# Attention: VectorE takes the next item's reciprocal ahead of the copy of this item's transposes

## Chip, cores and metric

The kernel runs on one core of one Trainium2 chip. The metric is the device time of one execution in microseconds (us); lower is better. All times in this document are device times or lie inside the span of one profiled execution.

## What is computed

The reference is one layer of a hybrid decoder. A prompt of 1024 tokens goes through an mLSTM branch and, in parallel, through an attention branch; eight decoding samples go with it. Both branches are merged by gates, projected, and followed by a feed-forward part. The change touches the attention of the prompt alone, which for each block of 128 queries is this (cut):

```python
def nsa_attend(q, q_pos, kc, vc, k_blk, v_blk, k_win, v_win, win_pos, gates):
    p_c = masked_softmax(einsum('btghd,bjgd->btghj', qg, kc), valid_c)        # 32 compressed keys
    o_c = einsum('btghj,bjgd->btghd', p_c, vc)
    ...                                                                       # here all 16 blocks are selected
    p_s = masked_softmax(einsum('btghd,btgnd->btghn', qg, ks), kpos <= q_pos) # all keys up to the query
    o_s = einsum('btghn,btgnd->btghd', p_s, vs)
    p_w = masked_softmax(einsum('btghd,blgd->btghl', qg, k_win), valid_w)     # the last 512 keys
    o_w = einsum('btghl,blgd->btghd', p_w, v_win)
    return g[..., 0:1] * o_c + g[..., 1:2] * o_s + g[..., 2:3] * o_w
```

There are eight heads of 64 and two groups of keys and values. The order of instructions changes, no value does.

## The kernel before

The program is written out by hand: each engine has its own list of instructions, and semaphores between the lists are the only synchronisation. Nothing reorders an engine's list. The attention of the prompt takes the time from about 488 to 859 us of the span.

**Items.** The list `items` has 132 entries, four head pairs `j` of 33. The first entry of a pair (`k is None`) does the softmax over the compressed keys for both heads and all eight query tiles. The others are one query tile `i` (0 to 7), one kind and one head `e`: kind 0 is the window (at most five blocks of 128 keys; two masks when `i` is 4 or more), kind 1 all keys so far (`i + 1` blocks). So the width of an item grows from one block to eight within each head pair, and drops to one again at the next. Below, "item n" is the n-th entry.

**One item through the engines.** TensorE multiplies queries and keys into PSUM (`att_S`, L2159; two PSUM places, by the parity of the item). VectorE adds the mask (L1531, and L1533 for the second one) and takes the negative row maximum (`att_max`, L1537). ScalarE takes the exponential and, with an accumulator that it reads out in an instruction of its own, the row sum (`att_exp`, L1051). VectorE takes the reciprocal of the sum (`att_rec`, L1557). GpSimd multiplies the row by it and by the gate (L894). TensorE transposes the result block by block into PSUM banks A and B (`att_T`, L2176). VectorE copies what lies in bank A to SBUF, ScalarE what lies in bank B (`take_T`, both at L527). TensorE multiplies by the values for both heads at once (`att_PV`, L2198, with L2193 for the compressed part). An item of up to four blocks uses one bank alone: in the trace head 0 goes through VectorE's copy and head 1 through ScalarE's. From five blocks on every item has a copy of four blocks or less on each of the two engines. For the first entry of a pair `att_rec` is `cmp_scale` (L1545 to L1549, five instructions), its transposes are at L2173 and its copies at L522. Between two pairs the queries of the next pair are transposed (L2137) and copied with a scale (L1560 on VectorE, L1059 on ScalarE).

**What sets the order.** In step n of the loop TensorE does the transposes of n, the scores of n+2, and, after a head 1, the values of the pair that ended with n-1. VectorE does, in step n before the change, the copy of n, the reciprocal of n+1, and mask and maximum of n+2:

```python
for n, (j, k, e) in enumerate(items):
    take_T(dve, nc.vector.tensor_copy, n, 0)
    if n + 1 < NI:
        att_rec(n + 1)
    if n + 2 < NI:
        ...
        att_max(n + 2)
```

The reciprocal waits for ScalarE's exponential of n+1 (`s_exp`), the copy for TensorE's transposes of n (`s_pt`), the mask for the scores of n+2 (`s_S`). On TensorE the transposes of an item wait until the earlier contents of their bank are copied (`s_ev`) and until GpSimd has scaled the item (`s_scaled`); the values wait for the copies.

Of the kernel before, what the change touches and what calls it, by code (L numbers as in the profile page):

```python
# [120 lines left out]
def build(nc, t, outs):  # L121
# [3 lines left out]
    with ExitStack() as ctx:  # L125
# [147 lines left out]
        def unit_at(t):  # L273

            return t - (t + PAIR - 1) // PAIR
# [27 lines left out]
        def pv_before(j, k):  # L303
            return j * 2 * NT + k
# [68 lines left out]
        def mg_landed(load):  # L373
# [8 lines left out]

        slots[1].append(("arena", 35808))
        rw_raw = [[room(x, D) for _, x in slots[0]],
                  [hT[:, :, :].rearrange("p a b -> p (a b)")[:, x:x + D] for _, x in slots[1][:4]] + [room(slots[1][4][1], D)]]
        rw_lo = [[fr(f"rw_lo{r}{j}", w, x, D) for j, (w, x) in enumerate(slots[r])] for r in range(2)]
        rw_hi = [[fr(f"rw_hi{r}{j}", w, x + D, D) for j, (w, x) in enumerate(slots[r])] for r in range(2)]
# [116 lines left out]
        def take_q(eng, copy, j, bank):  # L504

            eng.wait_ge(s_pt[bank], fills_Q[j][bank][1] + 1)
            for e in range(2):
                for half in range(2):
                    ins = copy(qT_[e][half * HD:(half + 1) * HD, bank * 512:(bank + 1) * 512], ps[e * HD:(e + 1) * HD, 4 + bank, :])
            ins.then_inc(s_ev[bank], 1)  # L510

        def take_T(eng, copy, t, bank):

            j, k, e = items[t]
            for b, blocks, turn in fills_T[t][0]:
                if b != bank:
                    continue
                eng.wait_ge(s_pt[b], turn + 1)
                if k is None:
                    if j:  # L520
                        eng.wait_ge(s_pv, pv_before(j - 1, 2 * NT - 2) + 1)
                    copy(pcT[b], ps[0:2 * NCMP, 4 + b, :]).then_inc(s_ev[b], 1)  # L522
                else:
                    u = unit_at(t)
                    if u >= 3:
                        eng.wait_ge(s_pv, (u - 3) // 2 + 1)
                    copy(ptbuf[u % 3][:, blocks[0] * P:(blocks[-1] + 1) * P], ps[:, 4 + b, 0:len(blocks) * P]).then_inc(s_ev[b], 1)  # L527
# [7 lines left out]
        def _(sp):  # L535
# [147 lines left out]
            def load_merge(load):  # L683
                w, (landed, _) = mg_weights(load), mg_landed(load)
                cols = slice((load % KD) * P, (load % KD + 1) * P)
                if load == 2:
                    sp.wait_ge(landed, 64)
                if load >= 3:
                    sp.wait_ge(*mg_done(load - 2))
                for dst, src in zip(w, (w_in[:, :, C_GA:C_GB], w_in[:, :, C_GB:D_IN], wpa, wpb)):  # L690
                    sp.dma_start(dst, src[:, :, cols]).then_inc(landed, 16)
# [542 lines left out]
        def _(dve):  # L1234
# [86 lines left out]
            for u in range(NA):  # L1321
                j, n = u // 10, A_SEQ[u % 10]
# [216 lines left out]
            def cmp_scale(t):  # L1539

                j = items[t][0]
                dve.wait_ge(s_exp, t + 1)
                flat = csum.rearrange("p i e -> p (i e)")
                p3 = pc.rearrange("p i e c -> p (i e) c")
                step(nc.vector.tensor_reduce(flat, p3, AX.X, ALU.add))  # L1545
                step(nc.vector.reciprocal(flat, flat))
                step(nc.vector.tensor_tensor(csum, csum, gts[:, :, 6 * j:6 * j + 6:3], ALU.mult))
                step(nc.vector.tensor_scalar(csum[:, 0, :], csum[:, 0, :], cst("cmp_one")[:, 0:1], None, ALU.mult))
                nc.vector.tensor_tensor(p3, p3, flat.unsqueeze(2).to_broadcast([P, 2 * NT, NCMP]), ALU.mult).then_inc(s_cscaled, 1)  # L1549

            def att_rec(t):
                if items[t][1] is None:
                    cmp_scale(t)
                    return
                u = unit_at(t)
                dve.wait_ge(s_exp, t + 1)
                nc.vector.reciprocal(rec[:, u % 4:u % 4 + 1], rsum[:, u % 4:u % 4 + 1]).then_inc(s_rec, 1)  # L1557
# [6 lines left out]
            att_max(1)  # L1564
            att_rec(0)
            for n, (j, k, e) in enumerate(items):
                take_T(dve, nc.vector.tensor_copy, n, 0)
                if n + 1 < NI:
                    att_rec(n + 1)
                if n + 2 < NI:  # L1570
                    if items[n + 2][1] is None:
                        take_q(dve, scaled_q, j + 1, 0)
                    att_max(n + 2)
# [904 lines left out]
```

## Time and profile before

| what | value |
|---|---|
| median of 3 runs | 2216.45 us (2211.65 to 2219.78) |
| profiled execution, its own time | 2207.16 us |
| its span, first to last instruction | 2205.1 us |
| mean granted TensorE clock, share of full | 0.964 |
| PE, DVE, ACT, POOL busy in the span | 94%, 35%, 22%, 18% |
| attention of the prompt, 487.87 to 858.71 us | 370.84 us |
| busy in it: PE, DVE, ACT, POOL | 305.26, 237.06, 148.43, 101.03 us |
| head pairs in it (from the scores of the first entry) | 89.93, 94.13, 92.05, 94.73 us |

PE is TensorE's matmuls, DVE VectorE, ACT ScalarE, POOL GpSimd. A matmul's end is modelled, so TensorE's busy time is above what it needs. What is done beside TensorE in other stages (before 488 and after 859 us) isn't touched.

### The profile page before, as it was taken

To read this page: it belongs to the slowest core of one execution; us is meant where nothing else is said; L and a number is where in the kernel's file an instruction comes from. 1 tells how busy PE (TensorE), PEld (TensorE's weight loads), DVE (VectorE), ACT (ScalarE), POOL (GpSimd) and SP (SyncE) were. 2 spreads that over 40 slices of the span, in tenths; PEclk is the share of its full clock that TensorE was granted. 3 is DMA by queue.
4 is the path that set the end of the run, shared out by engine and by line. 5 is a ranking of instruction groups with operands and counts; after the bars stand their busy time and mean duration, and the time that the engine had idled before them with its cause. 6 is when DMAs were issued, how large, how long until landed. Compare 5 with 4: busy or idle time off the path is not lost.

```text
span 2205.1 us, 28146 instructions
## 1 busy us (share of the span) xinstructions
PE 2072.5 (94%) x11199; PEld 1595.1 (72%) x11199; DVE 774.1 (35%) x1449; ACT 477.8 (22%) x878; POOL 392.8 (18%) x447
## 2 busy tenths in 40 slices
PE   4999999988888888999999998899999999999998
PEld 2555677765555555666676676699999999978875
DVE  3111234476565665411201226611111111144344
ACT  4000000134343433111200115511111111123232
POOL 0000021213232222211000015300000000045553
PEclk9999999997797989999989999999999999999999
DMA  9342000004000003553333434421112121144453
GB/s 361 106 146 102 20 20 20 20 31 130 1 1 1 1 1 92 141 143 104 86 86 87 114 105 162 135 58 45 51 39 58 39 58 39 38 164 152 162 183 106
DMA packets 179146, 188.01 MB, mean 85 GB/s; under 512 B 9957, under 2 KB 149325, under 8 KB 178574
## 3 DMA queue, kind: packets, MB, share of 16 engines
q1 hardware_dynamic: 179022, 186.26, 27.0%
q8 instruction: 89, 1.46, 0.3%
q14 instruction: 35, 0.29, 0.0%
HBM read 173.89 MB, written 16.53 MB: 86 GB/s over the span
## 4 chain that ended last, share of the span: by engine, by line
PE 85%; DVE 6%; DMA 2%; POOL 2%; issue 2%; ACT 2%; SPq 0%; ACTq 0%; POOLq 0%; DVEq 0%
PE ps L2405 22%; PE ps L2322 16%; PE ps L1961 14%; PE ps L2359 4%; PE ps L2357 4%; PE ps L2358 4%; PE ps L2176 3%; PE ps L2198 3%; PE ps L2159 2%; POOL arena L894 2%; DMA arena<-in_w_ada 1%; DVE arena L527 1%; PE ps L1911 1%; PE ps L2256 1%; PE ps L2300 1%
## 5 line engine op out<-in xcount | busy, mean ns | idle before, releaser
L2405 PE MATMUL ps<-h_hi,wup_hi 128*128 128x344 f32 x1056 | 338.9, 321 | 6.1 <-issue 4.2
L2405 PE MATMUL ps<-h_lo,wup_hi 128*128 128x344 f32 x1056 | 339.5, 322 | 0.0
L2405 PE MATMUL ps<-h_hi,wup_lo 128*128 128x344 f32 x1056 | 339.3, 321 | 0.0
L1961 PE MATMUL ps<-arena,hT 128*128 128x386 f32 (+2 forms) x1152 | 322.3, 435 | 5.7 <-DVEq L1308 4.8
L1961 PEld LDWEIGHTS ps<-arena,hT 128*128 128x128 f32 x1152 | 215.7, 191 | 102.1 <-issue 17.5
L925 POOL CAST ra_hi<-arena 128x384 fp32r<-128x384 f32 (+1 forms) x90 | 51.3, 570 | 905.5 <-PE ps L2405 464.6
L2322 PE MATMUL ps<-hT,arena 128*128 128x344 f32 x704 | 211.9, 460 | 0.0
L2405 PEld LDWEIGHTS ps<-h_hi,wup_hi 128*128 128x128 f32 x1056 | 199.7, 189 | 6.9 <-issue 6.1
L2405 PEld LDWEIGHTS ps<-h_lo,wup_hi 128*128 128x128 f32 x1056 | 199.5, 189 | 0.0
L2405 PEld LDWEIGHTS ps<-h_hi,wup_lo 128*128 128x128 f32 x1056 | 199.4, 189 | 0.0
L2357 PE MATMUL ps<-rw_hi,ra_hi 128*128 128x512 f32 x480 | 190.3, 396 | 8.9 <-DVE arena L1742 7.1
L2359 PE MATMUL ps<-rw_lo,ra_hi 128*128 128x512 f32 x480 | 189.4, 395 | 0.0
L2358 PE MATMUL ps<-rw_hi,ra_lo 128*128 128x512 f32 x480 | 188.3, 392 | 0.0
L2322 PEld LDWEIGHTS ps<-hT,arena 128*128 128x128 f32 x704 | 134.3, 192 | 70.6 <-issue 4.9
L894 POOL TENSOR_SCALAR arena<-arena 128x640 f32<-128x640 f32 (+7 forms) x128 | 100.0, 781 | 265.5 <-DVE arena L1557 265.5
L1703 DVE TENSOR_TENSOR rw_lo<-hT,rw_hi 128x1024 fp32r<-128x1024 f32 x65 | 90.4, 1395 | 141.8 <-ACT rw_hi L1111 141.8
L2176 PE MATMUL ps<-const,arena 128*128 128x128 f32 x528 | 96.4, 311 | 45.3 <-POOL arena L894 44.9
L1051 ACT ACTIVATE arena<-ps,arena 128x640 f32<-128x640 f32 (+7 forms) x128 | 89.8, 701 | 178.1 <-DVE arena L1537 171.5
L931 POOL TENSOR_TENSOR ra_lo<-arena,ra_hi 128x384 fp32r<-128x384 f32 (+1 forms) x90 | 125.7, 1397 | 4.8
L2176 PEld LDWEIGHTS ps<-const,arena 128*128 128x128 f32 x528 | 61.6, 152 | 89.4 <-POOL arena L894 78.5
L2322 PE MATMUL ps<-arena 128*128 128x344 f32 x384 | 121.0, 470 | 0.1
L1314 DVE TENSOR_TENSOR arena<-ps,arena 128x386 f32<-128x386 f32 (+2 forms) x72 | 35.1, 487 | 228.8 <-PE ps L1961 228.6
(405 smaller groups left out, 2466.5 us busy)
## 6 DMA issues: line engine op xcount, KB each, us to landing
hT<-in_w_down SPq DMA_DIRECT2D x65, 512.0 KB, 3.2
arena<-in_w_ada SPq DMA_DIRECT2D x12, 2048.0 KB, 10.6
arena<-in_w_up SPq DMA_DIRECT2D x44, 512.0 KB, 4.3
arena<-in_w_in SPq DMA_DIRECT2D x30, 512.0 KB, 5.3
arena<-in_w_out SPq DMA_DIRECT2D x24, 512.0 KB, 3.8
arena<-in_cache_cmp_kv SPq DMA_DIRECT2D x64, 128.0 KB, 2.1
arena<-in_cache_slc_kv SPq DMA_DIRECT2D x128, 64.0 KB, 1.8
arena<-in_w_in SPq DMA_DIRECT2D x4, 1544.0 KB, 11.9
```

Source lines behind the costliest of these rows:

```text
L894: nc.gpsimd.tensor_scalar(pbuf[u % 3][:, 0:nb * P], pbuf[u % 3][:, 0:nb * P], rec[:, u % 4:u % 4 + 1], gts[:, i, col:col + 1], ALU.mult, A ...
L931: nc.gpsimd.tensor_tensor(lo[:, 0:n], src[:, k, cols], hi[:, 0:n], ALU.subtract).then_inc(s_ra, 1)
L1051: nc.scalar.activation(pbuf[u % 3][:, 0:n], sp_[:, 512 - n // 2:512 + n // 2], ACT.Exp, bias=nmx[:, u % 4:u % 4 + 1], accum_out=rsum[:, u ...
L1703: nc.vector.tensor_tensor(rw_lo[rnd][at][:, :], rw_raw[rnd][at], rw_hi[rnd][at][:, :], ALU.subtract).then_inc(s_rlo, 1)
L1961: ins = nc.tensor.matmul(ps[:, bank, 0:width], hT[:, k, n * P:(n + 1) * P], w[:, k, 0:width], start=(k == 0), stop=(k == KD - 1))
L2176: ins = nc.tensor.transpose(ps[:, 4 + b, x * P:(x + 1) * P], pbuf[unit_at(t) % 3][:, o * P:(o + 1) * P], ident)
L2198: ins = nc.tensor.matmul(out[e], Pm[:, lo + o, vlo:vlo + HD], ptbuf[(u - 1 + e) % 3][:, o * P:(o + 1) * P], start=False, stop=(kind == 1 a ...
L2322: ins = nc.tensor.matmul(ps[:, bank, 0:TG], w[:, k, :], src[:, k, q * TG:(q + 1) * TG], start=(k == 0), stop=(k == kn - 1))
L2357: nc.tensor.matmul(out, ra_hi[rnd][a][:, rows], rw_hi[rnd][w][:, cols], start=first, stop=False)
L2358: nc.tensor.matmul(out, ra_lo[rnd][a][:, rows], rw_hi[rnd][w][:, cols], start=False, stop=False)
L2359: ins = nc.tensor.matmul(out, ra_hi[rnd][a][:, rows], rw_lo[rnd][w][:, cols], start=False, stop=last)
L2405: ins = nc.tensor.matmul(ps[:, bank, 0:TG], w[:, k0 + k, :], h[:, k, toks], start=(k == 0 and j == 0), stop=(k == KD - 1 and j == 2))
```

## The change

In the loop of VectorE the call of `take_T` for item n and that of `att_rec` for item n+1 trade places. Nothing else changes: no instruction is added or taken away, no semaphore and no wait; the lists of the four other engines are the same word for word.

```diff
@@ -1564,9 +1564,9 @@
             att_max(1)
             att_rec(0)
             for n, (j, k, e) in enumerate(items):
-                take_T(dve, nc.vector.tensor_copy, n, 0)
                 if n + 1 < NI:
                     att_rec(n + 1)
+                take_T(dve, nc.vector.tensor_copy, n, 0)
                 if n + 2 < NI:
                     if items[n + 2][1] is None:
                         take_q(dve, scaled_q, j + 1, 0)
```

VectorE's list in the wide part of the first head pair, before; L527 is the copy, L1557 the reciprocal, L1531 (and L1533) the mask, L1537 the maximum, and in brackets are the semaphores waited for:

```order
L527 COPY arena<-ps 128x512 [waits att_pv,pt_A]
L1557 RECIPROCAL arena<-arena 128x1 [waits att_exp]
L1531 TENSOR_TENSOR ps<-ps,const 128x128 [waits att_S]
L1537 TENSOR_REDUCE arena<-ps 128x1 [waits att_exp,dve_steps]
L527 COPY arena<-ps 128x512 [waits att_pv,pt_A]
L1557 RECIPROCAL arena<-arena 128x1 [waits att_exp]
```

The same place after:

```order
L1537 TENSOR_REDUCE arena<-ps 128x1 [waits att_exp,dve_steps]
L1557 RECIPROCAL arena<-arena 128x1 [waits att_exp]
L527 COPY arena<-ps 128x512 [waits att_pv,pt_A]
L1531 TENSOR_TENSOR ps<-ps,const 128x128 [waits att_S]
L1537 TENSOR_REDUCE arena<-ps 128x1 [waits att_exp,dve_steps]
L1557 RECIPROCAL arena<-arena 128x1 [waits att_exp]
```

The copy stood between a maximum and the reciprocal that follows it; now it stands between the reciprocal and the next mask.

VectorE's list at the border between two head pairs, before; L1545 to L1549 are `cmp_scale` of the next pair, L522 the copy of its transposes:

```order
L527 COPY arena<-ps 128x512
L1545 TENSOR_REDUCE arena<-arena 128x16
L1546 RECIPROCAL arena<-arena 128x16
L1547 TENSOR_TENSOR arena<-arena 128x16
L1548 TENSOR_SCALAR arena<-arena,const 128x2
L1549 TENSOR_TENSOR arena<-arena 128x512
L1531 TENSOR_TENSOR ps<-ps,const 128x128
L1537 TENSOR_REDUCE arena<-ps 128x1
L522 COPY arena<-ps 64x512
L1557 RECIPROCAL arena<-arena 128x1
```

The same place after:

```order
L1545 TENSOR_REDUCE arena<-arena 128x16
L1546 RECIPROCAL arena<-arena 128x16
L1547 TENSOR_TENSOR arena<-arena 128x16
L1548 TENSOR_SCALAR arena<-arena,const 128x2
L1549 TENSOR_TENSOR arena<-arena 128x512
L527 COPY arena<-ps 128x512
L1531 TENSOR_TENSOR ps<-ps,const 128x128
L1537 TENSOR_REDUCE arena<-ps 128x1
L1557 RECIPROCAL arena<-arena 128x1
L522 COPY arena<-ps 64x512
```

All of `cmp_scale` has moved ahead of the copy of the last item of the pair, and the first reciprocal of the next pair ahead of the copy of the compressed transposes.

## Rows read from the trace of the kernel before

**Rows 1.** Stage 487.87:858.71 by line: group xcount | busy, mean | idle before <-releaser.

```profile
L894 POOL TENSOR_SCALAR arena<-arena 128x640 f32<-128x640 f32 (+7 forms) x128 | 100.0, 781 | 265.5 <-DVE arena L1557 265.5
...
L2176 PE MATMUL ps<-const,arena 128*128 128x128 f32 x528 | 96.4, 311 | 45.3 <-POOL arena L894 44.9
```

**Rows 2.** Timeline, two-mask item of five blocks: start, length, instruction [idle <-releaser].

```profile
635.44 0.19 ACT L1051 ACTIVATION_READ_ACCUMULATOR arena<-ps,arena 128x1 f32 x1
...
635.54 0.69 DVE L527 COPY arena<-ps 128x512 f32<-128x512 f32 x1 [0.83 <-PE ps L2176]
...
635.54 0.81 PE L2159 MATMUL ps<-arena 64*128 64x320 f32 x4
...
636.15 0.15 DVE L1557 RECIPROCAL arena<-arena 128x1 f32<-128x1 f32 x1
...
636.40 0.30 DVE L1531 TENSOR_TENSOR ps<-ps,const 128x128 f32<-128x128 f32 x1
...
636.93 0.82 DVE L1537 TENSOR_REDUCE arena<-ps 128x1 f32<-128x640 f32 x1
...
637.33 0.77 PE L2176 MATMUL ps<-const,arena 128*128 128x128 f32 x5 [0.98 <-POOL arena L894]
...
638.49 0.19 ACT L1051 ACTIVATION_READ_ACCUMULATOR arena<-ps,arena 128x1 f32 x1
...
638.71 0.17 DVE L1557 RECIPROCAL arena<-arena 128x1 f32<-128x1 f32 x1
```

**Rows 3.** Chain that ended last, second head pair: start, length, what.

```profile
625.42 0.17 DVE arena L1557
...
636.40 0.88 POOL arena L894
```

**Rows 4.** Timeline, items of six and of eight blocks: mask, end of softmax.

```profile
638.99 0.30 DVE L1531 TENSOR_TENSOR ps<-ps,const 128x128 f32<-128x128 f32 x1
...
641.12 0.19 ACT L1051 ACTIVATION_READ_ACCUMULATOR arena<-ps,arena 128x1 f32 x1
...
665.19 0.30 DVE L1531 TENSOR_TENSOR ps<-ps,const 128x128 f32<-128x128 f32 x1 [0.34 <-PE ps L2159]
...
668.02 0.16 DVE L1557 RECIPROCAL arena<-arena 128x1 f32<-128x1 f32 x1 [0.44 <-ACT arena L1051]
```

**Rows 5.** Timeline, items of four blocks, second head pair.

```profile
616.68 0.30 DVE L1531 TENSOR_TENSOR ps<-ps,const 128x128 f32<-128x128 f32 x1 [0.25 <-PE ps L2159]
...
618.05 0.69 DVE L527 COPY arena<-ps 128x512 f32<-128x512 f32 x1 [0.34 <-PE ps L2176]
...
618.73 0.28 DVE L1531 TENSOR_TENSOR ps<-ps,const 128x128 f32<-128x128 f32 x1
...
621.07 0.30 DVE L1531 TENSOR_TENSOR ps<-ps,const 128x128 f32<-128x128 f32 x1 [0.33 <-PE ps L2159]
```

**Rows 6.** Timeline, border between the second and the third head pair.

```profile
666.89 0.69 DVE L527 COPY arena<-ps 128x512 f32<-128x512 f32 x1
...
667.64 0.66 PE L2137 MATMUL ps<-const,arena 128*128 128x128 f32 x4 [0.35 <-DVE arena L527]
...
676.96 0.60 ACT L1042 ACTIVATE arena<-ps 128x512 f32<-128x512 f32 x1 [5.17 <-DVE ps L1527]
...
678.76 0.69 DVE L527 COPY arena<-ps 128x512 f32<-128x512 f32 x1 [1.84 <-PE ps L2176]
...
680.84 0.69 DVE L1549 TENSOR_TENSOR arena<-arena 128x512 f32<-128x512 f32 x1
...
681.59 1.07 PE L2173 MATMUL ps<-const,arena 128*64 128x128 f32 x8 [1.56 <-DVE arena L1549]
```

**Rows 7.** Windows: stretch, length, busy of PE PEld DVE ACT POOL, PEclk, DMA, GB/s.

```profile
690.00:702.00 12.00, 11.70 (x58) 6.42 (x57) 6.26 (x20) 4.35 (x15) 3.28 (x6) 0.50 0.01 2
...
713.00:724.00 11.00, 8.35 (x73) 5.14 (x72) 8.22 (x19) 4.46 (x13) 4.05 (x5) 1.00 0.01 1
```

**Rows 8.** Timeline, the same transposes at the border before, other clock.

```profile
588.28 1.92 PE L2173 MATMUL ps<-const,arena 128*64 128x128 f32 x8 [1.40 <-DVE arena L1549]
```

## The prediction, as it was put on record

> **What bounds the kernel now.** I read four views in this order: the groups of the attention stage by line, the timeline of a few items, the chain that ended last, and the timeline of a border between head pairs.
>
> By line [rows 1], GpSimd's 128 scalings waited 265.5 us in all for VectorE's reciprocal, and TensorE's transposes waited 44.9 us for GpSimd. So no engine is full in this stage; a ring of waits sets the pace: scores, mask, maximum, exponential, reciprocal, scaling, transposes, and the scores of two items later.
>
> The timeline of a five-block item [rows 2] shows where the copy stands. The accumulator read of the exponential began at 635.44 and took 0.19, so the sum was there at 635.63. VectorE was by then in the copy of the item before (635.54, 0.69), and the reciprocal began at 636.15: half a microsecond late. The chain [rows 3] goes on from there through the scaling (636.40, 0.88) to the transposes at 637.33 [rows 2]. This is what the new order takes away.
>
> The same rows show the other side. From mask to maximum to exponential to reciprocal, VectorE and ScalarE wait for each other: the mask at 636.40, the maximum at 636.93, the accumulator at 638.49 plus 0.19, the reciprocal at 638.71 [rows 2]. In the old order the copy is done while ScalarE computes the exponential, in time in which VectorE has nothing else. In the new order VectorE's list holds the reciprocal, which waits for that exponential, ahead of the copy; so the copy starts only when the exponential is over, and the next mask comes after the copy.
>
> **The change, part by part.** No instruction is added or removed, so only places count.
>
> *The ring in the wide items (i from 4 on, 16 items in each head pair).* Every one of these items has a copy of four blocks on VectorE. After the change one item costs at least: mask to reciprocal, then the copy, then the next mask. From rows:
>
> - mask to the earliest reciprocal, five blocks and two masks: 638.71 - 636.40 = 2.31 [rows 2];
> - six blocks, one mask: 638.99 to 641.12 + 0.19 + 0.03 (the 0.03 as between 638.68 and 638.71 in rows 2) = 2.35; eight blocks: 668.02 - 665.19 = 2.83 [rows 4]. That is 0.24 for a block, so seven blocks are 2.59 and five with one mask 2.11;
> - a copy holds up the next instruction by 636.15 - 635.54 = 0.61 [rows 2]; a reciprocal by about 0.08, since copy and reciprocal together take 618.73 - 618.05 = 0.68 before the mask [rows 5]. Together 0.70.
>
> So an item takes 3.01 (five blocks, two masks), 2.81, 3.05, 3.29 or 3.53 us (one mask, five to eight blocks). In a head pair each of these kinds comes twice for one i, and the two-mask kind twice for each of the four i. From the reciprocal of the first wide item to that of the last are 15 items: 7 x 3.01 + 2 x (2.81 + 3.05 + 3.29 + 3.53) = 46.4 us. Before, the same stretch went from 625.42 [rows 3] to 668.02 [rows 4], 42.6 us. That is +3.8 for a head pair, **+15.3** for four. Nothing else ends later than this ring: GpSimd's scaling (0.88) and TensorE's transposes (0.77) and scores (0.81) [rows 2] follow a reciprocal within 2.6 us, and the mask that needs them comes a whole item plus the copy later, at 3.7. For the same reason the earlier reciprocal buys nothing here: the scaling starts at once, and then the ring is waited for.
>
> *The narrow items (i below 4).* Here only head 0 has a copy on VectorE, eight in a head pair, of one to four blocks. If each were exposed in full it would cost 0.61 for four blocks and, by the shape of the copies, about 0.48, 0.35 and 0.21 for three, two and one: 3.3 us for a head pair, at most 13 in all. Some is covered. The copy at 618.05 was followed by the mask at 618.73 [rows 5], which had waited for no one; with the reciprocal first (earliest at 618.55: its mask was at 616.68 [rows 5], and four blocks take 2.11 - 0.24 = 1.87) the copy starts at 618.63 and the mask at 619.25: +0.5. The next mask, at 621.07, had waited 0.33 for TensorE's scores [rows 5], and a shift of the mask before it by 0.5 uses that up only in part. Followed from item to item, the copies of kind 0 cost 0.36, 0.43 and 0.5 for two, three and four blocks, and those of kind 1 about 0.1 each, being behind a wait for TensorE's scores; the copies of one block cost nothing, since the early reciprocal gives as much back. About 1.5 for a head pair, **+6.0** in all; bounds 0 and 13.
>
> *The three borders between head pairs.* Two things happen. First, `cmp_scale` no longer waits behind the copy of the last item. The exponential ended at 676.96 + 0.60 = 677.56, but the copy came first, at 678.76, because its transposes were late, and `cmp_scale` began 0.61 after it, at 679.37; its last instruction ended at 680.84 + 0.69 = 681.53, and the transposes at 681.59 waited for it [rows 6]. Now it runs from 677.6 to 679.8, then the copy needs 0.69 to free the bank, and the transposes start at about 680.45: -1.14. Second, the copy of the item before the last moves behind the last reciprocal, from 666.89 to 668.02 + 0.08 = 668.10 [rows 4, 6]. The transposes of the next queries, at 667.64, wait for it and start at about 668.85. ScalarE's part of them used to be second and to wait for its own copy, so only 0.8 of these 1.2 us reach the scores of the next pair. Net -0.33 at a border, **-1.0** for three; bounds -1.5 (all the gain, and the transposes of the last item were no limit either) and +0.8 each.
>
> *Sum.* 15.3 + 6.0 - 1.0 = +20.3 us. The profiled span becomes 2205.1 + 20.3 = 2225.4, its execution 2207.16 + 20.3 = 2227.5. That execution was 9.3 us below the median of the runs shown, so against the median: 2216.45 + 20.3 = **2236.8 us**, 0.9% slower.
>
> **The clock.** In narrow items the granted clock was 0.50 of full, 1.2 GHz (690 to 702 us, TensorE busy 11.70 of 12.00 us); from 713 to 724 it was 1.00, 2.4 GHz, with TensorE busy 8.35 of 11.00 [rows 7]. A ring slower by a tenth makes TensorE less busy, but 76% in that window was no reason for the lower level, so I leave the clock as it is in the sum.
>
> The Trainium skill, in "TensorE: Matmul & The Clock Gate", section "Part 1: The HAM clock gate (the "warmup" mystery)", says that the throttled state is the default and that activity releases it. By that rule a TensorE which waits more might be released later or throttled again, and the sum would be that of the third rival; the window at 76% speaks against it in the wide items, and no row here shows a busy share below that over several items at full clock.
>
> **The rivals.**
>
> *Faster: the copy finds cover elsewhere.* If the next mask still waited for TensorE's scores, the copy would lie in that wait, and the half microsecond at 636.15 would be won. Place: the second item of every pair of heads in the wide part, 8 in a head pair; price: 636.15 - 635.66 = 0.49 [rows 2]; 32 x 0.49 = 15.7, with the borders -16.7: 2199.7. It decides at the point where the scores land: they would have to end 0.70 or more after the reciprocal. In the rows the scores began at 635.54 and took 0.81, to 636.35, which is 0.7 after the sum was there (635.63) [rows 2]; but only because the transposes before them came late, and in the new order scores are ready about 1 us before the mask. Against it: it would need the wide stretch at 42 us or less, below the 46.4 that the list of VectorE needs.
>
> *No change: only part of the copy is exposed.* If 0.1 to 0.2 us more of each wide item overlapped than the rows show (the copy and the mask after it work on different PSUM banks), 60 items would cost 0.06 to 0.16 instead of 15.3 / 60 = 0.26, and with 2 for the narrow items and -1 for the borders 5 to 11 us come out: 2221 to 2227. For it: wide items before took 42.6 / 15 = 2.84, above the ring without the copy (46.4 - 15 x 0.61 = 37.3, or 2.48), so the ring was not the only limit. Against it: an overlap beyond the 0.08 of the 0.69 is in no row.
>
> *Slower still: the clock.* If the lower clock lasted two more query tiles in each narrow part, TensorE would be the limit there. Eight transposes took 1.92 at the low clock [rows 8] and 1.07 at the high one [rows 6], and TensorE was busy 8.35 us in the 11 us after the clock had risen [rows 7]; 8.35 x 1.8 = 15, less 11: +4 for a head pair, up to +16 in all, so 2253.
>
> *The change does nothing for GpSimd.* That is a part of the forecast, not a case of its own: the reciprocal stands earlier in the list, but the sums come later by the ring.
>
> **How the numbers follow.** Forecast (ring of VectorE and ScalarE with the copy in it) 0.74; faster 0.05; part exposed 0.11; clock 0.10. The forecast's own range follows from its bounds: the ring's +15.3 with 0.05 on each of 60 items (3 us either way), the narrow items from 2 to 10, the borders from -3 to +1, and some 4 us by which the runs of before lie apart: 2224 to 2251. It leaves out the faster case, most of the part-exposed one and half of the clock's, so I keep 2224 to 2252. A difference of 0.5% (11 us) is about what a measurement of this kernel can tell from none: faster 0.05, same 0.12, slower 0.83.
>
> **What would show it.** In the changed profile, in wide items: the copy at L527 starts within 0.1 us of the reciprocal, and the mask 0.6 us after the copy without waiting for TensorE; VectorE waits for ScalarE at every reciprocal, some 0.96 us (from 636.93 + 0.82 to 638.71 in rows 2), where the copy lay before; the stretch of 15 items takes 46 us, the stage 391. At the borders the transposes at L2173 start about 1 us sooner after the exponential. I am wrong if the mask after the copy waits for TensorE's scores in most wide items, if the wide stretch stays below 44 us, or if the clock at 2.4 GHz begins later in each head pair than now.

## The result, and the profile after

The changed kernel takes 2237.07 us (median of 6 runs, 2232.61 to 2244.30), the kernel before 2214.05 us in the same comparison (6 runs, 2209.86 to 2219.78). The ratio is 1.0105, with a 95% interval of 1.0081 to 1.013: slower by 23.0 us. The forecast for the change was +20.3, on a median of before of 2216.45.

The profiled execution of the changed kernel took 2238.33 us, its span is 2236.3 us, and its mean granted clock 0.954 (before: 0.964). The attention of the prompt runs from 487.13 to 890.65 us, 403.52 us, against 370.84 before. The engines have hardly more to do there than before (DVE 230.06 us busy, ACT 146.54, POOL 101.51); what has grown is waiting, and TensorE's modelled busy time, 323.43 against 305.26. The mean granted clock of the stage is 0.80, before 0.85. So the 32.7 us that the stage lost between these two executions are not all due to the order of instructions: the one before had a higher clock than the typical run, the one after a slightly lower one. How much of the loss is the clock's is the last question below.

To compare kernels I cut each head pair at reciprocals (L1557): *narrow* is from the first reciprocal of the pair to that of the first wide item, *wide* from there to the last reciprocal of the pair (15 items), *border* from there to the first of the next pair. All in us, one profiled execution each, head pairs 1 to 4:

| kernel | narrow | wide | border |
|---|---|---|---|
| before | 33.58 35.43 34.60 35.57 | 42.60 42.60 42.61 42.60 | 16.10 14.84 14.76 |
| after | 38.45 37.01 38.65 38.69 | 45.72 48.30 48.30 48.27 | 14.82 15.49 15.53 |
| e1_wide_only | 33.56 34.59 36.59 33.73 | 45.78 46.78 45.53 45.78 | 17.14 17.13 17.15 |
| e2_narrow_only | 34.41 37.91 39.45 39.70 | 42.52 42.53 44.84 43.92 | 15.66 16.10 15.67 |
| e3_border_only | 35.04 36.56 33.97 34.45 | 42.63 42.63 42.63 42.64 | 14.23 13.93 14.24 |
| e4_fill | 36.71 37.13 35.40 37.12 | 46.98 46.99 46.99 46.99 | 16.03 15.51 16.00 |
| e5_wide_head1 | 33.10 36.63 35.68 37.13 | 41.65 41.67 41.67 41.66 | 15.68 15.15 15.57 |
| e6_wide_head0 | 35.86 35.54 37.52 34.71 | 43.61 43.60 43.61 43.60 | 14.78 16.10 14.77 |
| e7_last_head0 | 33.56 35.66 37.47 37.66 | 42.60 42.60 42.60 42.61 | 16.27 17.44 16.28 |
| e8_small_copy | 38.97 34.37 38.16 37.05 | 42.00 42.01 42.95 42.00 | 12.98 13.39 14.36 |
| e9_head1_border | 35.44 33.98 38.66 36.10 | 41.67 41.70 41.64 41.68 | 13.92 14.22 13.74 |
| e10_head1_border_fill | 37.31 36.78 37.69 38.69 | 41.66 41.70 41.66 41.64 | 12.61 12.60 12.61 |

**The ring.** The timeline of the changed kernel, an item of five blocks with two masks, which answers to [rows 2] (start, length, engine, line, operation; in brackets the idle time before and who ended it):

```profile
639.70 0.19 ACT L1051 ACTIVATION_READ_ACCUMULATOR arena<-ps,arena 128x1 f32 x1
...
639.93 0.16 DVE L1557 RECIPROCAL arena<-arena 128x1 f32<-128x1 f32 x1 [0.95 <-ACT arena L1051]
...
640.01 0.69 DVE L527 COPY arena<-ps 128x512 f32<-128x512 f32 x1
...
640.61 0.29 DVE L1531 TENSOR_TENSOR ps<-ps,const 128x128 f32<-128x128 f32 x1
...
641.13 0.82 DVE L1537 TENSOR_REDUCE arena<-ps 128x1 f32<-128x640 f32 x1
...
642.69 0.19 ACT L1051 ACTIVATION_READ_ACCUMULATOR arena<-ps,arena 128x1 f32 x1
...
642.91 0.16 DVE L1557 RECIPROCAL arena<-arena 128x1 f32<-128x1 f32 x1 [0.95 <-ACT arena L1051]
```

The reciprocal now follows the accumulator read at once. But VectorE has been idle for 0.95 us before it, while ScalarE computed the exponential; the copy starts 0.08 after the reciprocal and holds the mask up by 0.60. The mask waits for nobody. From reciprocal to reciprocal it is 2.98 us.

The VectorE queue doesn't look past the waiting reciprocal: five transposes of this kernel began at 635.55 and took 0.76, so their bank was full by 636.31, and the copy of it began at 637.22, right behind the reciprocal of 637.14. The Trainium skill, in "TensorE: Matmul & The Clock Gate", section "Architectural detail: the array is 16× 32×32, not 1× 128×128", says that the queues of ScalarE and VectorE keep strict order; this trace agrees.

The waits of the stage in the changed kernel (waiter <- releaser: us in all, times, longest):

```profile
POOL arena L894 <- DVE arena L1557: 297.7, 128, 14.3
...
DVE arena L1557 <- ACT arena L1051: 109.4, 127, 1.3
...
DVE arena L527 <- PE ps L2176: 9.4, 7, 1.5
```

The same view of the kernel before:

```profile
DVE arena L527 <- PE ps L2176: 46.8, 69, 3.2
...
DVE arena L1557 <- ACT arena L1051: 31.3, 58, 1.0
```

The copies' wait for TensorE has gone from 46.8 to 9.4 us, and in its place the reciprocals wait 109.4 instead of 31.3 us for the exponential. GpSimd's wait for the reciprocal is longer too, 297.7 instead of 265.5 [rows 1]: each reciprocal comes sooner after its exponential, but the exponentials come later.

**The border.** Second to third head pair of the changed kernel, which answers to [rows 6]:

```profile
680.10 0.69 DVE L527 COPY arena<-ps 128x512 f32<-128x512 f32 x1
...
680.84 1.77 PE L2137 MATMUL ps<-const,arena 128*128 128x128 f32 x8 [1.73 <-DVE arena L527]
...
691.04 0.60 ACT L1042 ACTIVATE arena<-ps 128x512 f32<-128x512 f32 x1 [6.00 <-DVE ps L1527]
...
693.15 0.69 DVE L1549 TENSOR_TENSOR arena<-arena 128x512 f32<-128x512 f32 x1
...
693.76 0.68 DVE L527 COPY arena<-ps 128x512 f32<-128x512 f32 x1
...
694.59 1.89 PE L2173 MATMUL ps<-const,arena 128*64 128x128 f32 x8 [0.31 <-DVE arena L527]
```

From the exponential (L1042) to the transposes (L2173) it is 694.59 - 691.04 = 3.55 us; before it was 681.59 - 676.96 = 4.63 [rows 6]. That is the forecast gain, 1.08. But the transposes of the queries (L2137) are now eight in a row behind the copy that moved, where half of them had been done before.

**The clock.** Windows of the changed kernel (stretch, length, busy of PE PEld DVE ACT POOL, granted clock, DMA share, GB/s): the first in the wide part of the second head pair, the second in the narrow part of the third, 21 to 28 us after the first reciprocal of the pair (695.50):

```profile
642.00:654.00 12.00, 9.12 (x62) 5.28 (x62) 7.52 (x18) 4.64 (x13) 3.73 (x4) 0.85 0.01 1
...
716.60:723.60 7.00, 6.76 (x37) 3.95 (x35) 3.11 (x9) 2.65 (x8) 2.07 (x3) 0.50 0.00 0
```

The kernel before, at the same distance from the first reciprocal of that pair (682.86):

```profile
704.00:711.00 7.00, 5.68 (x49) 3.45 (x50) 4.71 (x13) 3.38 (x11) 2.13 (x4) 1.00 0.00 0
```

The clock falls inside the first window of the changed kernel. Two groups of transposes there:

```profile
647.10 0.77 PE L2176 MATMUL ps<-const,arena 128*128 128x128 f32 x5
...
650.22 1.44 PE L2176 MATMUL ps<-const,arena 128*128 128x128 f32 x6 [1.52 <-POOL arena L894]
```

Five transposes take 0.77 us, as at 2.4 GHz before; the next six, after TensorE has waited 1.52 us for GpSimd, take 1.44. This is in the wide part, where the kernel before never shows it: its wide stretch is 42.60 four times. In the changed kernel three of four wide stretches are 48.3 instead of 45.7, so 2.6 us each went this way in the profiled execution. In all three the clock is down once, for 6 to 7 us, around the start of query tile 6: two steps from reciprocal to reciprocal take 3.4 to 3.5 and 5.0 to 5.1 us instead of 2.99 and 2.98, and the other 13 steps are as long as in the first head pair. In the narrow part the clock comes back, for the rest of that part, 28 to 30 us after the first reciprocal of a head pair; in the kernel before it took 20 to 25 us.

### The profile page after: what moved, and what is told of

It reads as the page before. It is cut to its first block, busy times and chain, and to the rows that moved or that the text cites. A ratio compares the mean times of both kernels' runs of the same rounds, so it can differ in the third digit from the quotient of the medians.

```text
span 2236.3 us, 28146 instructions
## 1 busy us (share of the span) xinstructions
PE 2089.6 (93%) x11199; PEld 1607.9 (72%) x11199; DVE 765.5 (34%) x1449; ACT 475.8 (21%) x878; POOL 393.1 (18%) x447
## 4 chain that ended last, share of the span: by engine, by line
PE 83%; DVE 6%; issue 4%; ACT 2%; DMA 2%; POOL 2%; SPq 0%; ACTq 0%; POOLq 0%; DVEq 0%
PE ps L2405 22%; PE ps L2322 15%; PE ps L1961 13%; PE ps L2357 4%; PE ps L2359 4%; PE ps L2358 4%; PE ps L2176 3%; PE ps L2198 2%; PE ps L2159 2%; POOL arena L894 2%; DVE arena L1537 1%; DMA arena<-in_w_ada 1%; PE ps L1911 1%; ACT arena L1051 1%; PE ps L2256 1%
## 5 line engine op out<-in xcount | busy, mean ns | idle before, releaser
L2176 PE MATMUL ps<-const,arena 128*128 128x128 f32 x528 | 103.0, 328 | 60.1 <-POOL arena L894 59.1
L894 POOL TENSOR_SCALAR arena<-arena 128x640 f32<-128x640 f32 (+7 forms) x128 | 100.5, 785 | 297.7 <-DVE arena L1557 297.7
L2176 PEld LDWEIGHTS ps<-const,arena 128*128 128x128 f32 x528 | 66.6, 162 | 105.0 <-POOL arena L894 90.3
L2357 PEld LDWEIGHTS ps<-rw_hi,ra_hi 128*128 128x128 f32 x480 | 90.7, 189 | 33.3 <-POOL ra_lo L931 7.9
```

What stands on the lines that cost most here:

```text
L894: nc.gpsimd.tensor_scalar(pbuf[u % 3][:, 0:nb * P], pbuf[u % 3][:, 0:nb * P], rec[:, u % 4:u % 4 + 1], gts[:, i, col:col + 1], ALU.mult, A ...
L2176: ins = nc.tensor.transpose(ps[:, 4 + b, x * P:(x + 1) * P], pbuf[unit_at(t) % 3][:, o * P:(o + 1) * P], ident)
L2357: nc.tensor.matmul(out, ra_hi[rnd][a][:, rows], rw_hi[rnd][w][:, cols], start=first, stop=False)
```

## The experiments

**Theory:** the copy, put behind a reciprocal that waits, lengthens the ring of VectorE and ScalarE in the wide items. **Rivals:** the clock is the main loss; or it is the narrow items and the borders. In the expectations the theory is called R, the clock C. The first three kernels do one part of the change each. All are written in VectorE's loop like this, with another condition:

```diff
+                ahead = n + 1 < NI and (CONDITION)
+                if ahead:
+                    att_rec(n + 1)
                 take_T(dve, nc.vector.tensor_copy, n, 0)
-                if n + 1 < NI:
+                if n + 1 < NI and not ahead:
                     att_rec(n + 1)
```

Below, BORD is `k is None or items[n + 1][1] is None`, and WIDE is `not BORD and k // 2 >= 4`.

### Only the wide items

```diff
+                ahead = n + 1 < NI and (WIDE)
```

> The order is changed in the wide items alone (query tiles 4 to 7; not at the borders between head pairs). Theory R (the copy is now in the ring of VectorE and ScalarE): the stretch of 15 wide items is 45.7 us where the clock stays high (42.6 before), so +12.5 us, about 2226.5 against 2214. Theory C (most of the loss is TensorE's clock, which falls because TensorE is less busy): the clock falls in this stretch as it did in three head pairs of the changed kernel, another 2.6 us each, and the narrow items (33.6 to 35.6 us from first to first wide) stay as before. R alone +12, R with C +20.

Measured: 2230.61 us (4 runs) against 2211.66, ratio 1.0084 (1.0063 to 1.0105), +19. The wide stretches take 45.53 to 45.78 us in three head pairs and 46.78 in one. The borders, 17.14, are longer than before, though the border's own part of the change isn't in: the transposes of the next queries wait for the moved copy of the item before the last. The scores of the next pair start 5.37 us after the last reciprocal (576.91 to 582.28) against 3.91 before (668.02 to 671.93). So most of the loss is here, and it is the ring (about 3.1 a head pair, 12.6 in all) and a piece of border that hangs on it. The time is near the +20 that was expected with the clock, but not for that reason: the clock fell in one of the four wide stretches, the one of 46.78, and cost 1 us there. The borders took 5.7 us, and part of that is the clock too (e7_last_head0 below).

### Only the narrow items

```diff
+                ahead = n + 1 < NI and (not BORD and k // 2 < 4)
```

> The order is changed in the narrow items alone (query tiles 0 to 3). Theory R: +1.5 us for a head pair, +6 in all, the steps of query tiles 0 to 3 each a little longer, the wide stretch 42.6 as before. Theory C: the clock rises a query tile later, the step of query tile 3 is 11.5 us instead of 9.15, and +10 to +14 come out in all.

Measured: 2220.45 us (10 runs) against 2211.66, ratio 1.0034 (1.002 to 1.0049), +8.8; the mean clock of its runs is 0.9587 against 0.961. The narrow stretch of the first head pair is 0.8 longer than before, that of the others 2.5 to 4.9. Two wide stretches, which this kernel leaves as they were, are 44.84 and 43.92 instead of 42.53: the clock is at the lower level in their first steps. So this part costs something itself, and something through the clock.

### Only the borders

```diff
+                ahead = n + 1 < NI and (BORD)
```

> The order is changed only at the borders: the compressed part's scaling ahead of the copy of a pair's last item, and the first reciprocal of a pair ahead of the copy of the compressed transposes. Theory R: the transposes of the compressed part start 3.5 us after their exponential instead of 4.6, and nothing is lost, since the last reciprocal of a pair keeps its place: -1.1 for each of three borders, -3.4 in all, 2211 against 2214. Rival: hidden behind TensorE's values that follow, 0.

Measured: 2208.48 us (12 runs) against 2211.66, ratio 0.998 (0.9967 to 0.9992), -3.2. The timeline of this kernel at the first border; its TensorE lines count three higher, so L2176 is here the transposes of [rows 8]:

```profile
583.51 0.60 ACT L1042 ACTIVATE arena<-ps 128x512 f32<-128x512 f32 x1 [6.00 <-DVE ps L1527]
...
585.63 0.69 DVE L1549 TENSOR_TENSOR arena<-arena 128x512 f32<-128x512 f32 x1
...
586.24 0.68 DVE L527 COPY arena<-ps 128x512 f32<-128x512 f32 x1
...
587.07 1.04 PE L2176 MATMUL ps<-const,arena 128*64 128x128 f32 x8 [0.57 <-DVE arena L527]
```

Exponential to transposes: 3.56 us instead of 4.63. This part of the change is a gain by itself. The three parts add up to 19.0 + 8.8 - 3.2 = 24.6 against 23.0 for the whole, so they are nearly additive, within what the runs scatter.

### The whole change, with TensorE kept busy

The order is that of the changed kernel. Three matmuls whose result nobody reads stand on TensorE ahead of the wait for GpSimd's scaling (`s_scaled`) of each wide item.

```diff
+                if k is not None and k // 2 >= 4:
+                    b, _, turn = fills_T[t][0][0]
+                    pe.wait_ge(s_ev[b], turn)
+                    for _ in range(3):
+                        nc.tensor.matmul(ps[:, 4 + b, 0:P], ident, ident, start=True, stop=True)
```

> The changed kernel, with three matmuls of 128 columns added on TensorE ahead of each wide item's transposes, while these wait for GpSimd; nobody reads them. Theory R alone: no gain, 0 to +3 us on the changed kernel's 2237, since TensorE gets more work. Theory C: the clock no longer falls in the wide stretch, which is 45.7 us in all four head pairs instead of 48.3 in three, so -5 to -8 us, about 2230.

Measured: 2235.39 us (4 runs) against 2211.66, ratio 1.0098 (1.0078 to 1.0118), +23.7. The same window as above, of this kernel:

```profile
642.00:654.00 12.00, 11.55 (x104) 8.33 (x102) 7.66 (x18) 4.76 (x13) 3.40 (x4) 1.00 0.00 1
```

The clock stays at 1.00, and all four wide stretches are equal, 46.98 to 46.99. So what lengthened three of them from 45.7 to 48.3 was the clock, and it doesn't fall when TensorE is given work in its waits. But the unread matmuls themselves cost 46.98 - 45.72 = 1.26 a head pair, so nothing that shows is won in all: the -5 to -8 us on the changed kernel that were expected of theory C didn't come. At a steady clock the wide part still loses 46.98 - 42.60 = 4.4 a head pair, 3.1 of it without the unread matmuls: the clock isn't the main cause.

The Trainium skill, in "TensorE: Matmul & The Clock Gate", section "Part 1: The HAM clock gate (the "warmup" mystery)", says that the throttled state is the default and activity releases it; the 0.85 without and 1.00 with these matmuls agree with it.

### Only the copies of head 1, only those of head 0

If every exposed copy costs 0.6 by itself, half of the copies cost half of the loss. If the ring only binds when both are in it, one of two is cheap.

```diff
+                ahead = n + 1 < NI and (WIDE and e == 1)
```

> The order is changed in the wide items only in the steps of head 1, where the reciprocal of before came half a microsecond after its sum; the steps of head 0 and the borders stay as before. Theory R, followed from item to item with the times of before: the reciprocal after head 1 comes 0.5 us sooner, the copy after it still ends before the scores that the next mask waits for, and the copies of head 0 stay hidden under the exponential; with one copy of two in it, the ring needs 41.5 us for the wide stretch, a little less than the 42.6 of before: 0 to -4 us in all. Rival N (each moved copy costs its own share, half of the 19 us of all wide items): +6 to +9.

```diff
+                ahead = n + 1 < NI and (WIDE and e == 0 and k < 2 * NT - 1)
```

> The order is changed in the wide items only in the steps of head 0 (without the last such step of each head pair). Theory R: the copy of head 0 now comes after the exponential and shifts the next mask by 0.3 us, but the reciprocal after that waits for the copy of head 1 anyway, so the wide stretch stays at 42.6 to 43.2: 0 to +3 us. Rival N: +6 to +9. If this and the run with head 1 each cost little, the loss of both together is one ring that closes only with both copies in it.

Measured: head 1 alone 2208.50 us (12 runs) against 2210.65, ratio 0.9978 (0.9967 to 0.999), -2.2; head 0 alone 2218.26 us (10 runs), ratio 1.003 (1.0014 to 1.0045), +7.6. A wide stretch is 41.66 with head 1, 0.94 below before, and 43.60 with head 0, 1.0 above. Both together give +3.1: not the sum, which would be about zero. Rival N falls with head 1, which gained. The +7.6 of head 0 lie in N's range all the same, above the 0 to +3 that were expected: 4.0 are the four wide stretches, and the mean clock of its runs was lower too (0.9593 against 0.9613).

The timeline with head 1 alone:

```profile
634.57 0.16 DVE L1557 RECIPROCAL arena<-arena 128x1 f32<-128x1 f32 x1 [0.95 <-ACT arena L1051]
...
634.65 0.69 DVE L527 COPY arena<-ps 128x512 f32<-128x512 f32 x1
...
635.25 0.29 DVE L1531 TENSOR_TENSOR ps<-ps,const 128x128 f32<-128x128 f32 x1
...
636.52 0.68 DVE L527 COPY arena<-ps 128x512 f32<-128x512 f32 x1
...
636.64 0.80 ACT L1051 ACTIVATE arena<-ps,arena 128x640 f32<-128x640 f32 x1 [1.91 <-DVE arena L1537]
...
637.55 0.16 DVE L1557 RECIPROCAL arena<-arena 128x1 f32<-128x1 f32 x1 [0.36 <-ACT arena L1051]
```

One copy (634.65) is exposed behind its reciprocal; the other (636.52) lies under the exponential of 636.64 and is over before it ends. An item with the exposed copy takes 2.98, the one after it less, and no reciprocal is late.

With head 0 alone:

```profile
634.38 0.16 DVE L1557 RECIPROCAL arena<-arena 128x1 f32<-128x1 f32 x1 [0.95 <-ACT arena L1051]
...
634.46 0.69 DVE L527 COPY arena<-ps 128x512 f32<-128x512 f32 x1
...
635.06 0.29 DVE L1531 TENSOR_TENSOR ps<-ps,const 128x128 f32<-128x128 f32 x1
...
637.13 0.19 ACT L1051 ACTIVATION_READ_ACCUMULATOR arena<-ps,arena 128x1 f32 x1
...
637.14 0.69 DVE L527 COPY arena<-ps 128x512 f32<-128x512 f32 x1 [0.73 <-PE ps L2179]
...
637.75 0.15 DVE L1557 RECIPROCAL arena<-arena 128x1 f32<-128x1 f32 x1
```

Here the copy that stayed (head 1's, 637.14) waits for TensorE's transposes and makes the reciprocal late by 637.75 - 637.35 = 0.4, as in [rows 2], while the moved one (634.46) holds up its mask by 0.60: both prices are paid. So it was the head-1 copy that delayed a reciprocal in the kernel before, and only that one is worth moving. Over a whole wide stretch of the kernel before, the reciprocal comes 0.3 to 0.5 us after its sum four times, each time behind a head-1 copy; behind a head-0 copy it is late once, by 0.13.

### One copy for each head pair: the last of head 0

```diff
+                ahead = n + 1 < NI and (WIDE and e == 0 and k == 2 * NT - 1)
```

> The order is changed only in the step of each pair's last item of head 0 (query tile 7, all keys): its copy comes after the pair's last reciprocal, and the transposes of the next pair's queries wait for it. The prediction gave this 0.8 us at each of three borders, +2.4; the borders of the run with only wide items changed (17.14 us from the last reciprocal to the next first, against 14.8 to 16.1 before) say 2.0 each, +6.

Measured: 2216.30 us (12 runs) against 2210.65, ratio 1.0008 (0.9993 to 1.0024): the interval holds 1, so the time decides nothing between +2.4 and +6. The timeline does:

```profile
573.48 0.16 DVE L1557 RECIPROCAL arena<-arena 128x1 f32<-128x1 f32 x1 [1.27 <-ACT arena L1051]
...
573.56 0.69 DVE L527 COPY arena<-ps 128x512 f32<-128x512 f32 x1
...
574.30 1.09 PE L2140 MATMUL ps<-const,arena 128*128 128x128 f32 x8 [1.63 <-DVE arena L527]
...
577.98 3.63 PE L2153 MATMUL ps<-arena 64*128 64x32 f32 x32 [2.58 <-ACT arena L1059]
```

TensorE waits 1.63 us for the one moved copy, and the scores of the next pair start 577.98 - 573.48 = 4.50 us after the last reciprocal instead of 3.91: 0.6 at a border with the clock at full. In e1_wide_only the same step cost 1.5, of which 1.97 - 1.09 = 0.9 is that the query transposes ran at the lower clock.

### The whole change with a small copy

In wide items VectorE copies one block of the four, so three quarters of the copy are left out; the order is that of the changed kernel.

```diff
-        last = blocks[-1]
+        last = blocks[0] if bank == 0 and k // 2 >= 4 else blocks[-1]
```

> The changed kernel, with VectorE copying only one block of four in the wide items; the other three blocks are left out, so the values there are old ones. Theory R: a copy of 0.21 instead of 0.61 in the ring, 0.4 less for each of 15 items: the wide stretch goes from 45.7 to about 40 us, if TensorE's chain lets it (42 was its pace before), so -16 to -23 us on 2237, at or below the kernel before. Theory C: the copies hardly matter, -5 at most.

Measured: 2208.36 us (10 runs) against 2210.65, ratio 0.998 (0.9964 to 0.9996); that is 28.7 below the changed kernel's median, more than the 16 to 23 that were expected: the wide stretches no longer lose 2.6 us each to the clock as three did there, and the three borders are 5.1 us shorter in all. The timeline (lines count one higher):

```profile
637.74 0.17 DVE L1558 RECIPROCAL arena<-arena 128x1 f32<-128x1 f32 x1 [0.95 <-ACT arena L1052]
...
637.82 0.29 DVE L528 COPY arena<-ps 128x128 f32<-128x128 f32 x1
...
638.02 0.29 DVE L1532 TENSOR_TENSOR ps<-ps,const 128x128 f32<-128x128 f32 x1
...
646.48 0.30 DVE L1532 TENSOR_TENSOR ps<-ps,const 128x128 f32<-128x128 f32 x1 [0.47 <-PE ps L2163]
```

The mask is held up 0.20 instead of 0.60, and the wide stretch falls from 45.7 to 42.0. So the exposed length of the copy is the cost. This is 3.7 us for 14 copies shortened by 0.4, that is 5.6, so not all of what was taken away came back. The last line shows what holds the rest: with the short copy the mask waits for TensorE's scores in some items, 1.6 us over four of them in the second head pair.

### What the parts say together: head 1 and the borders

```diff
+                ahead = n + 1 < NI and (BORD or WIDE and e == 1)
```

> The new order only where it gained: in the wide items' steps of head 1, and at the borders. Theory R: the two gains lie in different stretches and add up: the wide stretch 41.7 us, the border 14.1; -2.2 and -3.2, so about -5.4 us, 2205.5 against 2211. Rival: the clock takes part of it back, -3 or less.

Measured: 2201.27 us (12 runs, 2198.85 to 2208.63) against 2210.66 (18 runs), ratio 0.996 (0.9946 to 0.9974), **-9.4**. It is faster than both kernels, and by more than the -5.4 expected. Its wide stretches are 41.64 to 41.70, its borders 13.74 to 14.22. That is 4 x 0.93 = 3.7 and about 3.8 over the three borders; the rest to 9.4, some 2, is about what the slightly higher clock of its runs would give (0.9627 against 0.9614; last section). Its narrow stretches, which this kernel leaves alone, vary between 33.98 and 38.66.

### The same with unread matmuls at the borders

To e9_head1_border are added 12 unread matmuls on TensorE ahead of the compressed scores of head pairs 2 to 4, and, in the way of e4_fill, two ahead of the transposes of each item of query tile 0.

```diff
+                    if j:
+                        for _ in range(12):
+                            nc.tensor.matmul(ps[:, bank, 384:512], ident, ident, start=True, stop=True)
```

> The kernel with the new order in head 1's wide steps and at the borders, and with matmuls that nobody reads on TensorE where it waits: twelve of 128 columns ahead of the compressed scores of the later head pairs, two ahead of the transposes of query tile 0. Theory C (the clock in the narrow items is worth time): the mean clock goes up from 0.961; by the runs of before, in which 0.01 of mean clock goes with 15 us, each 0.003 more is worth some 5 us, so -5 to -12 against the same kernel without them. If the clock in the narrow part doesn't hang on those waits: 0 to +3.

Measured: 2203.89 us (8 runs) against 2210.66, ratio 0.9966 (0.9953 to 0.9978); no gain over e9_head1_border, where -5 to -12 were expected. The mean clock of its runs is 0.969 against 0.9627, and the borders are 12.61 instead of about 14. The 35 us after the last reciprocal of the first head pair, in e9_head1_border and in this kernel:

```profile
572.60:607.60 35.00, 28.36 (x207) 19.73 (x206) 19.12 (x53) 12.61 (x38) 7.23 (x12) 0.71 0.01 1
```

```profile
574.69:609.69 35.00, 29.97 (x243) 22.29 (x242) 19.24 (x52) 12.01 (x37) 6.57 (x11) 0.80 0.00 1
```

The clock is 0.80 instead of 0.71 there, but VectorE and ScalarE did no more in the 35 us (52 and 37 instructions against 53 and 38). What the border gained, the first query tile lost: it took 9.2 to 10.5 us instead of 7.2 to 8.9. In the first head pair, where both kernels run it at 0.50 of the clock, it took 10.18 against 8.51, so the added matmuls themselves stood in the way there. A higher clock bought with TensorE's time wasn't worth it.

## Why the prediction was right, and where it was not

The forecast was 2236.8, measured 2237.07; the direction, the mechanism of the main term and the size of the sum held. That the two times agree to 0.3 us is chance: the difference is +23.0 where +20.3 was forecast, on a median of before that came out 2.4 lower, and terms in the sum were off with opposite signs.

- **The ring** was right step by step. Five blocks with two masks: 3.01 forecast, 2.98 measured; VectorE waits 0.95 us at the reciprocal (0.96 forecast), and the mask follows the copy by 0.60 without a wait. The term was 3.8 a head pair and measured 3.1 where the clock is steady (45.72 and 45.78 against 42.60). One copy was counted too many. The first of the 15 steps has none on VectorE, as the item before it is the last narrow one and is of head 1, which goes through ScalarE. The timeline of the changed kernel shows that step: it takes 634.35 - 631.71 = 2.64, with no copy in it and the mask waiting 0.17 for TensorE:

```profile
631.71 0.16 DVE L1557 RECIPROCAL arena<-arena 128x1 f32<-128x1 f32 x1 [0.95 <-ACT arena L1051]
...
632.04 0.30 DVE L1531 TENSOR_TENSOR ps<-ps,const 128x128 f32<-128x128 f32 x1 [0.17 <-PE ps L2159]
...
634.35 0.16 DVE L1557 RECIPROCAL arena<-arena 128x1 f32<-128x1 f32 x1 [0.95 <-ACT arena L1051]
```

  Without that copy the forecast would have been 46.4 - 0.6 = 45.8, which is what was measured: +12.6 in all instead of +15.3.
- **"The earlier reciprocal buys nothing here"** holds for the whole change, but not for its halves: with head 1's copy alone moved it buys 0.94 a head pair. The prediction summed a ring of equal items, and didn't ask which of the two copies had made the reciprocal late. Its rival "faster" named the place, the second item of each pair of heads, but priced it at 8 times 0.49 a head pair, where the reciprocal before was late by 0.3 or more only four times; and the 0.94 that there was to gain went with the first item's copy, which was moved too.
- **The narrow items**, +1.5 a head pair forecast. Measured +8.8 in all by e2_narrow_only. At 15 to 16 us for 0.01 of mean clock (last section), the 0.0023 by which its runs lay below those of before are about 3.6, which leaves some 5.2, or 1.3 a head pair: an estimate. Whole narrow stretches don't separate the two, since those of kernels that leave them untouched vary by as much (33.56 to 37.66 in e7_last_head0). Query tiles at the same clock do. Tiles 1 and 3 of the first head pair, before:

```profile
504.36:512.38 8.02, 7.64 (x40) 4.28 (x40) 4.30 (x15) 3.17 (x11) 2.21 (x4) 0.50 0.62 240
...
522.14:531.29 9.15, 7.37 (x68) 4.56 (x64) 6.04 (x16) 4.24 (x12) 3.07 (x4) 1.00 0.07 8
```

  And in e2_narrow_only:

```profile
504.28:512.64 8.36, 7.64 (x40) 4.27 (x40) 4.27 (x14) 3.06 (x11) 2.21 (x4) 0.50 0.57 219
...
522.15:531.86 9.71, 7.55 (x68) 4.56 (x64) 5.87 (x16) 4.23 (x12) 3.08 (x4) 1.00 0.06 9
```

  The new order costs 0.34 in the one and 0.56 in the other, and 0.18 in tile 0 (6.83 against 6.65, both at 0.50): 1.1 without tile 2, in which the clock rose in both. So the 1.3 is about right.
- **The borders**, -1.0 forecast. The gain of `cmp_scale` was 1.08 where 1.14 was forecast. The loss behind the moved copy was 0.6 with the clock at full and 1.5 at the lower one, not 0.8. With the clock at full that is -0.5 at a border, -1.4 for three. But three borders sum to 45.84 us after against 45.70 before: zero. At the second and third one the query transposes and the compressed scores ran at the lower clock after and not before (the scores took 3.62 and 3.63 us instead of 2.80 and 2.70), which took the gain back.
- **The clock** was the step that failed: "76% in that window was no reason for the lower level, so I leave the clock as it is". One window with the clock up couldn't say what happens when TensorE's waits become longer. It fell in three of four wide parts and came back later in the narrow ones, which was one of the marks given for being wrong; it was lower at two of the borders; and the stage took 403.5 us in the profiled execution, not 391. The mean clock of the runs is 0.9552 against 0.9612. By 15 to 16 us for 0.01 that would be some 9 of the 23 us. The other way round, from single parts at a steady clock (12.6 for the ring, 5.2 for the narrow items, -1.4 for the borders: 16.4), 6.6 are left. So the clock took some 7 to 9 us, an estimate from two sides, where the sum had nothing; and the third rival, which put +16 on top of the forecast for it, was partly true.

So the sum came near because errors met: 2.7 too much in the ring, 0.8 in the narrow items and 0.4 at the borders by the estimates above, together 20.3 - 2.7 - 0.8 - 0.4 = 16.4, and 6.6 for a clock that was left out.

## What to carry to other kernels

On VectorE, whose queue kept its order here, work that stood ahead of a waiting instruction was hidden in that wait; putting the waiting instruction first made the work visible, even though that instruction itself no longer came late. Before trading two neighbours, ask of each occurrence which of them is late in the trace: moving only the head-1 copies of the wide items and the ones at the borders made -9.4 us out of +23.0. When an edit makes TensorE wait more, give the clock a term of its own from rows at both levels.

## What the runs showed of the hardware

- The time of one and the same kernel follows the mean granted clock from run to run: over 35 runs of the kernel before, 2205.23 to 2220.27 us at mean clocks of 0.965 to 0.956, with a correlation of -0.98 and some 16 us for 0.01 (15 in another set of 23 runs, 17.5 in one of 18). So most of what seems to be scatter goes with the clock. That it is when the clock rises in each head pair fits the traces above, but isn't shown: one execution of this kernel was profiled.
- In the wide part of the changed kernel the clock can be seen going down within a few us. These are windows of 4 us each, in the third head pair:

```profile
748.00:752.00 4.00, 3.00 (x31) 1.90 (x29) 2.58 (x6) 1.60 (x6) 1.25 (x2) 1.00 0.02 4
...
752.00:756.00 4.00, 3.34 (x14) 1.87 (x14) 2.51 (x7) 1.42 (x4) 1.59 (x2) 0.60 0.00 0
```

  VectorE and ScalarE do about the same in both (2.58 and 2.51, 1.60 and 1.42), while TensorE does 14 matmuls instead of 31 and looks busier, 3.34 instead of 3.00. A busy TensorE at a low clock is not more work.
- Unread matmuls held the clock at 1.00 through the wide part, and at the borders and in the first query tiles they raised the mean clock of the runs from 0.9627 to 0.969; neither time did the kernel get measurably faster.
